# Down matrices by output block, loaded behind each feed-forward stage's last gate/up slab

## The chip, the cores and the metric

The kernel runs on all 8 cores of one Trainium2 chip. Each core runs the same program on 1024 tokens of its own: cores 0 and 4 take the two sample sequences, the other six share the sixteen prompt sequences. Nothing passes between cores. The metric is the device time in microseconds of the slowest core; lower is better. A page of the profile and a trace come from one profiled execution, shown for its slowest core, core 0.

## What is computed

Two layers. Each is a half-step feed-forward block, a mixer and a second half-step feed-forward block, with a modulated RMS norm in front of each and a gated addition behind it. The change touches the feed-forward blocks only:

```
def swiglu(h, w_gate, w_up, w_down):
    return (jax.nn.silu(h @ w_gate) * (h @ w_up)) @ w_down

x = x + 0.5 * gate * swiglu(hh, ffn_gate, ffn_up, ffn_down)
```

with a model width of 1024 and a hidden width of 2816 = 22 x 128. Shift, scale and gate of every norm come from SiLU(cond) @ w_ada, a matrix of 1024 x 9216 for each layer.

## The kernel before

There are four feed-forward stages, `fi` = 0 to 3, and two mixers: stage 0, mixer 0, stage 1, stage 2, mixer 1, stage 3. Activations lie with features on partitions; the 1024 tokens are two halves `t` of 512 columns.

**A stage on TensorE.** The gate/up phase goes over 44 pairs (hidden block `f` of 128, half `t`). A pair is 16 matmuls of 128x128 by 128x512 at L381 (`mm8`): eight for the gate, eight for the up product. ScalarE takes SiLU of the first into `SG`, VectorE multiplies both into `HID`. A gate/up slab in SBUF holds two hidden blocks, so a slab serves four pairs, and a stage has eleven, `("f", fi, 0)` to `("f", fi, 10)`. The down phase then goes over t = 0, 1 and eight output blocks `d`: 22 matmuls at L455 add up in PSUM bank 4 or 5, by turns, and VectorE adds the gated result to `X` (L1061, `X<-pp,COEF,X`) and raises `s_xup`. Two banks mean that block g starts only when the `X` update of block g - 2 is done: `q.wait_ge(s_xup, g - 1)` (L450). Before the down phase of the kernel before, one wait stands for the whole down matrix: `q.wait_ge(s_wd, 16 * NG * (fi + 1))`.

**Modulation slabs in the same stages.** The columns of `w_ada` come in slabs of the same size. In stages 1 to 3, and in the gate/up phase of stage 0, VectorE multiplies a slab by SiLU(cond) and adds up its eight parts (`ada_add`, L1107: one `SCR<-RING,SCF` at L1065 and seven at L1061), between its other work, and TensorE adds over partitions afterwards (`ada_sum`, L400 and L401). The table `ADA_DN` puts some of these slabs into the down phase:

```
ADA_DN = {0: {0: (0, 8), 2: (0, 9), 4: (0, 6), 6: (0, 7)},
          1: {0: (1, 4), 3: (1, 5)},
          2: {0: (1, 11), 3: (1, 14)},
          3: {}}
```

In stages 1 and 2, `ada_add` waits for its slab behind the `X` update of block 0 (and of block 3, for the second slab). VectorE is in order, so the `X` update of block 1 is queued behind that wait. In stage 0 the four slabs are used by TensorE itself (L391) behind blocks 0, 2, 4 and 6.

**The loads.** All weights are f32 in HBM and bf16 in SBUF, and POOL issues them, which makes them one queue (q0). Slabs go through a ring `RING` of four slots; a list `LOADS` fixes their order and `SLOT` their slots, and `load` (L1503) waits until the slot's last user is done (`given_up`): `up_mm` for TensorE's gate/up products, `ada_sum` for VectorE's sums, `ada_mm` for TensorE's modulation products. A slab is 128 partitions x 4096 elements, 1 MiB in SBUF. The down matrix has its own place `WD`, [128, 22, 1024]; the kernel before loads it in eleven pieces of two hidden blocks, 512 KiB each (`load_down`, L1519 to L1527), between the stage's gate/up slabs (`ffn`, L1529). In mixer 0 `WD` is scratch, and in mixer 1 it holds the DFT tables; so the down loads of stages 1 and 3 wait for the mixer's last use, and those of stage 2 for stage 1's last down block (`s_dn` 32).

Of the kernel before, what the change touches and what calls it, by code (L numbers as in the profile page):

```python
# [8 lines left out]
BF16 = mybir.dt.bfloat16  # L9
# [3 lines left out]
D = 1024  # L13
T = 1024
DFF = 2816
NF = 22
NG = 11
# [94 lines left out]
def ffn_uses(fi):  # L112

    out = []
    for p, (f, t) in enumerate(PAIRS[fi]):
        if f % 2 == 0 and t == 0:
            out.append(("f", fi, f // 2))
        if p in ADA_GU[fi]:
            out.append(("a",) + ADA_GU[fi][p])
    return out + [("a",) + ADA_DN[fi][p] for p in sorted(ADA_DN[fi])]  # L120
# [49 lines left out]
def build():  # L170
# [3 lines left out]
    def din(name, shape, dt=F32):  # L174
        return nc.dram_tensor(name, list(shape), dt, kind="ExternalInput").ap()
# [4 lines left out]
    xin = din("xin", [2, 128, 8, 512])  # L180
    par_d = din("par", [128, NPAR])
    wgu_d = din("wgu", [4, NG, 128, 16, 256])
    wdn_d = din("wdn", [4, 128, NF, D])
    wada_d = din("wada", [2, 18, 128, 8, 512])
    win_d = din("win", [5, 128, 8, 512])
    wout_d = din("wout", [2, 2, 128, 8, 512])
# [13 lines left out]
    def sb(name, shape, dt):  # L200
        return es.enter_context(nc.sbuf_tensor(name, list(shape), dt))
# [1 line left out]
    X = sb("X", [128, 2, 8, 512], F32)  # L203
    H = sb("H", [128, 8, T], BF16)
    HID = sb("HID", [128, NF, T], BF16)
    WD = sb("WD", [128, NF, D], BF16)
    RING = sb("RING", [128, SLOTS, 16, 256], BF16)
    SCR = sb("SCR", [128, 30 * 512], BF16)
    ONESB = sb("ONESB", [128, 128], BF16)
# [11 lines left out]
    PS = [PP[i // 2][:, (i % 2) * 512:(i % 2) * 512 + 512] for i in range(8)]  # L221
# [10 lines left out]

    scr = SCR[:]
    hid = HID[:].rearrange("p f t -> p (f t)")
    wdr = WD[:].rearrange("p f t -> p (f t)")


    SQ = view(scr, 0, [8, 512], BF16)
# [42 lines left out]
    def sem(name):  # L281
        return es.enter_context(nc.semaphore(name))

    def tk(t):
        return slice(t * 512, (t + 1) * 512)
# [28 lines left out]
    def wm(jj, j):  # L314
# [3 lines left out]
    s_par, s_sb2, s_cs, s_ft, s_bd = sem("par_in"), sem("sbias_in"), sem("cs1_in"), sem("dft_in"), sem("bd_in")  # L318
    s_x = [sem("x_in0"), sem("x_in1")]
    s_ring = [sem(f"ring_in{i}") for i in range(SLOTS)]  # L320
    s_wd = sem("wd_in")
    s_ctx = sem("ctx_in")

    s_dsu, s_asu, s_one = sem("dve_setup"), sem("act_setup"), sem("v_ones")
# [4 lines left out]
    s_gm, s_um, s_sg, s_hid, s_dn, s_xup = (sem("gate_mm"), sem("up_mm"), sem("silu"), sem("hid"),  # L329
                                            sem("down_mm"), sem("x_ffn"))  # L330
# [40 lines left out]
    def pe_program(e):  # L371
        q = Eng(e)

        def filled(use):
            q.wait_ge(s_ring[SLOT[use]], FULL[use])

        def mm8(out, wv, cols, t, done, rows=None):
            for k in range(8):
                if rows is not None:
                    q.wait_ge(s_h, rows + k + 1)  # L380
                ins = e.matmul(out, wv[:, k, cols], H[:, k, tk(t)], start=k == 0, stop=k == 7)  # L381
            ins.then_inc(done, 1)

        def ada(l, s):
            n = ADA_N[l, s]
            filled(("a", l, s))
            q.wait_ge(s_adad, n)
            w = slab(("a", l, s))
            for cc in range(4):
                for k in range(8):  # L390
                    ins = e.matmul(PS[ADA_PS.get((l, s), 7)][:, cc:cc + 1], w[:, k, cc * 128:(cc + 1) * 128], SC[:, k:k + 1],  # L391
                                   start=k == 0, stop=k == 7)
            ins.then_inc(s_adam, 1)

        def ada_sum(l, s):

            q.wait_ge(s_adv, 10 * ADAV.index((l, s)) + 10)
            q.wait_ge(s_adad, ADA_N[l, s])
            for cc in range(4):
                e.matmul(PS[7][:, cc:cc + 1], ADH[:, cc * 128:(cc + 1) * 128], ONESB[:, 0:1], start=True, stop=False)  # L400
                ins = e.matmul(PS[7][:, cc:cc + 1], ADL[:, cc * 128:(cc + 1) * 128], ONESB[:, 0:1], start=False, stop=True)  # L401
            ins.then_inc(s_adam, 1)

        def ss(b, c):

            if c == 0 and b >= 2:
                q.wait_ge(s_rs, 2 * (b - 2) + 1)
            if c == 0 and b % 2 == 1:
                q.wait_ge(s_adad, ADA_BEFORE[b])
            q.wait_ge(s_sq, 8 * b + c + 1)  # L410
            e.matmul(PS[6 + b % 2], ONESB[:], SQ[:, c, :], start=c == 0, stop=c == 7).then_inc(s_ss, 1)  # L411

        def ss_added(b):

            q.wait_ge(s_rs, 2 * (b - 2) + 1)
            if b % 2 == 1:
                q.wait_ge(s_adad, ADA_BEFORE[b])
            q.wait_ge(s_sqa, 7 * ADDED.index(b) + 7)
            e.matmul(PS[6 + b % 2], ONESB[:], SQS, start=True, stop=True).then_inc(s_ss, 1)

        def ffn(fi):
            l, sub = fi // 2, (fi % 2) * 2
            b1 = NORM[l, sub] + 1
            for p, (f, t) in enumerate(PAIRS[fi]):
                pair = fi * NP + p
                filled(("f", fi, f // 2))
                w = RING[:, SLOT["f", fi, f // 2]]
                cols = slice((f % 2) * 128, (f % 2) * 128 + 128)
                pg = (pair % 2) * 2
                q.wait_ge(s_sg, pair - 1)  # L430
                mm8(PS[pg], w[:, 0:8], cols, t, s_gm, 8 * (b1 - 1 + t))
                if p == 0 and fi in (1, 3):
                    for c in range(6, 8):
                        ss(b1, c)
                q.wait_ge(s_hid, pair - 1)
                mm8(PS[pg + 1], w[:, 8:16], cols, t, s_um)
                if p == 4 and fi == 0:
                    for c in range(8):
                        ss(b1, c)
                if p == 0 and fi == 2:  # L440
                    ss_added(b1)
                if p - 6 in ADA_GU[fi]:
                    q.wait_ge(s_rs, 2 * b1 + 1)
                    ada_sum(*ADA_GU[fi][p - 6])
            q.wait_ge(s_wd, 16 * NG * (fi + 1))
            nb = NORM[(0, 1) if fi == 0 else (1, 0) if fi == 1 else (1, 1)] if fi < 3 else None
            for t in range(2):
                for d in range(8):
                    g = fi * 16 + t * 8 + d
                    q.wait_ge(s_xup, g - 1)  # L450
                    if fi == 1 and g < 18:
                        q.wait_ge(s_ox, 16)
                    for f in range(NF):
                        q.wait_ge(s_hid, fi * NP + POS[fi][f, t] + 1)
                        ins = e.matmul(PS[4 + g % 2], WD[:, f, d * 128:(d + 1) * 128], HID[:, f, tk(t)],  # L455
                                       start=f == 0, stop=f == NF - 1)
                    ins.then_inc(s_dn, 1)
                    if fi < 3:
                        if t == 0 and fi == 0 and d in ADA_DN[fi]:
                            ada(*ADA_DN[fi][d])  # L460
                        if t == 0 and fi > 0 and d - 4 in ADA_DN[fi]:
                            ada_sum(*ADA_DN[fi][d - 4])
                        if d == 0 and t == 1:
                            ss_added(nb)
# [1035 lines left out]
    def pool_program(e):  # L1500
        q = Eng(e)
# [14 lines left out]
                src, dst = wout_d[use[1], use[2]], slab(use)  # L1516
            e.dma_start(out=dst, in_=src).then_inc(s_ring[s], 16)  # L1517

        def load_down(fi, i):  # L1519

            if fi == 1:
                q.wait_ge(s_yb, 4)
            elif fi == 2:
                q.wait_ge(s_dn, 32)
            elif fi == 3:
                q.wait_ge(s_fm, 26)
            e.dma_start(out=WD[:, 2 * i:2 * i + 2, :], in_=wdn_d[fi][:, 2 * i:2 * i + 2, :]).then_inc(s_wd, 16)  # L1527

        def ffn(fi):  # L1529
            for use in ffn_uses(fi):  # L1530
                load(use)
                if fi == 0 and use[0] == "f" and 3 <= use[2] < 8:
                    for i in ((0, 1, 2, 3), (4, 5), (6, 7), (8, 9), (10,))[use[2] - 3]:
                        load_down(fi, i)
                    if use[2] == 7:
                        e.dma_start(out=BD[:], in_=bd_d).then_inc(s_bd, 16)
                if fi > 0 and use[0] == "f" and 1 <= use[2] < 10:
                    for i in ((0,), (1,), (2,), (3,), (4,), (5,), (6,), (7, 8), (9, 10))[use[2] - 1]:
                        load_down(fi, i)

        for use in ada_uses(ADA_PRO):
            load(use)
# [42 lines left out]
        for h in range(2):  # L1585
            e.dma_start(out=Vz[:, 8:10].rearrange("p a j f -> p (a j) f")[:, :, h * 128:h * 128 + 64],
                        in_=cv_d[h]).then_inc(s_ctx, 16)
# [155 lines left out]
def make_in_maps(inputs, cores):  # L1743
    f = lambda a: np.asarray(a, dtype=np.float32)
    ca = np.ascontiguousarray
    consts = _consts()

    def tiled(w, n):

        return ca(w.reshape(8, 128, -1, n).transpose(2, 1, 0, 3))  # L1750
# [4 lines left out]
    shared = {"cs1": consts["cs1"]}  # L1755
    wgu = []
    for l in range(2):
        for k in ("ffn1", "ffn2"):
            g, u = tiled(f(inputs[k + "_gate"])[l], 256), tiled(f(inputs[k + "_up"])[l], 256)
            wgu.append(np.concatenate([g, u], axis=2))  # L1760
    shared["wgu"] = ca(np.stack(wgu))
    shared["wdn"] = ca(np.stack([f(inputs[k + "_down"])[l].reshape(NF, 128, D).transpose(1, 0, 2)
                                 for l in range(2) for k in ("ffn1", "ffn2")]))
    shared["wada"] = ca(np.stack([tiled(f(inputs["w_ada"])[l], 512) for l in range(2)]))
    w = f(inputs["w_in"])[0]
# [33 lines left out]
    for c in cores:  # L1799
        m = dict(shared)  # L1800
        p = par0.copy()
# [51 lines left out]
```

## Time and profile before

| | |
|---|---|
| median of 3 runs | 1309.03 us (1308.01 to 1309.87) |
| the profiled execution's own time | 1308.38 us |
| its span on core 0, first to last instruction | 1306.8 us |
| spans of the eight cores | 1300.3 to 1306.8 us |
| TensorE busy | 1199.9 us (92%) |
| VectorE, ScalarE, POOL busy | 557.6, 418.1, 118.7 us |
| moved by the load queue q0 | 121.12 MB in 22096 packets |

All times in the views count from the span's start. The profiled execution's own time stands 1.6 us above its span, which is what lies around the instructions. A timeline row has its start, its length, engine, line, operation and operands, the number of instructions, and in brackets the idle time before it with what ended it. "MATMUL ... x16" in one row is a merged run of instructions; a few records are missing from a trace, so a full pair can stand as x15.

### The profile page before, as it was taken

To read this page: it belongs to the slowest core of one execution; us is meant where nothing else is said; L and a number is where in the kernel's file an instruction comes from. 1 tells how busy PE (TensorE), PEld (TensorE's weight loads), DVE (VectorE), ACT (ScalarE), POOL (GpSimd) and SP (SyncE) were. 2 spreads that over 40 slices of the span, in tenths; PEclk is the share of its full clock that TensorE was granted. 3 is DMA by queue.
4 is the path that set the end of the run, shared out by engine and by line. 5 is a ranking of instruction groups with operands and counts; after the bars stand their busy time and mean duration, and the time that the engine had idled before them with its cause. 6 is when DMAs were issued, how large, how long until landed. Compare 5 with 4: busy or idle time off the path is not lost.

```text
span 1306.8 us, 17368 instructions; the slowest of 8 cores (1300.3 to 1306.8 us)
## 1 busy us (share of the span) xinstructions
PE 1199.9 (92%) x6301; PEld 560.8 (43%) x6414; DVE 557.6 (43%) x840; ACT 418.1 (32%) x598; POOL 118.7 (9%) x170
## 2 busy tenths in 40 slices
PE   1599999999796689999899999999997999999998
PEld 1244444444342344444344444444444444444444
DVE  1133412345985665355536434445634353422111
ACT  3351111237775875411111341111134253111100
POOL 1001000012351010001100000100000000010000
PEclk8799999999897889999999999999997999999999
DMA  9979977415425278699991069999316335993011
GB/s 185 201 113 162 172 115 112 76 17 102 104 47 89 57 121 150 92 140 153 170 153 33 1 98 153 152 171 146 71 33 169 58 61 94 154 157 68 17 57 57
DMA packets 27938, 139.75 MB, mean 107 GB/s; under 512 B 5072, under 2 KB 5328, under 8 KB 15952
## 3 DMA queue, kind: packets, MB, share of 16 engines
q0 software_dynamic: 22096, 121.12, 57.9%
q1 hardware_dynamic: 5760, 17.52, 4.0%
q8 instruction: 53, 0.87, 0.3%
q14 instruction: 29, 0.24, 0.1%
HBM read 251.33 MB, written 8.40 MB: 199 GB/s over the span
## 4 chain that ended last, share of the span: by engine, by line
PE 80%; DMA 8%; ACT 4%; DVE 3%; issue 3%; POOL 0%; DVEq 0%; ACTq 0%; POOLq 0%
PE pp L381 43%; PE pp L455 23%; DMA RING<-wgu 6%; PE pp L484 4%; DMA RING<-wada 2%; PE pp L758 2%; ACT SCR L821 2%; PE pp L645 1%; PE pp L622 1%; PE pp L554 1%; PE pp L533 1%; PE pp L508 1%; PE pp L628 1%; ACT HID L821 1%; ACT H L821 1%
## 5 line engine op out<-in xcount | busy, mean ns | idle before, releaser
L381 PE MATMUL pp<-H,RING 128*128 128x512 bf16 x2821 | 629.9, 382 | 20.4 <-DMA RING<-wgu 10.5
L381 PEld LDWEIGHTS pp<-H,RING 128*128 128x128 bf16 x2880 | 281.7, 98 | 360.2 <-issue 31.2
L821 ACT ACTIVATE SCR<-pp 128x512 f32<-128x512 f32 (+1 forms) x226 | 150.5, 667 | 517.6 <-PE pp L381 470.6
L455 PE MATMUL pp<-HID,WD 128*128 128x512 bf16 x1378 | 303.8, 379 | 1.7
L1058 DVE TENSOR_TENSOR HID<-SCR,pp 128x512 bf16<-128x512 f32 x176 | 120.9, 687 | 360.8 <-PE pp L381 355.4
L455 PEld LDWEIGHTS pp<-HID,WD 128*128 128x128 bf16 x1408 | 137.2, 98 | 164.2
L1061 DVE SCALAR_TENSOR_TENSOR X<-pp,COEF,X 128x512 f32<-128x512 f32 x96 | 71.9, 751 | 215.6 <-PE pp L455 191.5
L821 ACT ACTIVATE SCR<-X 128x512 bf16<-128x512 f32 (+1 forms) x96 | 58.8, 625 | 217.1 <-DVE X L1061 187.2
L1061 DVE SCALAR_TENSOR_TENSOR SCR<-RING,SCF,SCR 128x512 f32<-128x512 bf16 x133 | 99.6, 749 | 8.7 <-DVE SCR L1061 0.5
L821 ACT ACTIVATE H<-SCR,MOD,COEF 128x512 bf16<-128x512 f32 x96 | 71.7, 805 | 20.2 <-DVE MOD L1058 13.8
L1058 DVE TENSOR_TENSOR SCR<-X,SCR 128x512 f32<-128x512 f32 x96 | 62.2, 687 | 20.9 <-ACT SCR L821 19.3
L1517 POOL DMA_DIRECT2D RING<-wgu x44 | 23.5, 534 | 386.7 <-PE pp L381 252.3
L391 PE MATMUL pp<-SC,RING 128*128 128x1 bf16 x544 | 16.4, 164 | 35.0 <-DMA RING<-wada 31.5
L1517 POOL DMA_DIRECT2D RING<-wada x36 | 20.0, 556 | 313.3 <-PE pp L381 229.9
L622 PE MATMUL pp<-RING,SB 128*128 128x256 bf16 (+1 forms) x160 | 25.1, 290 | 23.4 <-DVE HID L1343 12.2
L1058 DVE TENSOR_TENSOR SCR<-SCR 128x512 f32<-128x512 f32 (+1 forms) x61 | 41.9, 686 | 4.8 <-ACT SCR L821 2.5
L484 PE MATMUL pp<-H,RING 128*128 128x512 bf16 x158 | 39.3, 379 | 0.2
L645 PE MATMUL pp<-SCR,HID 128*128 128x256 bf16 (+1 forms) x224 | 34.2, 283 | 0.3 <-DVE HID L1058 0.3
L1527 POOL DMA_DIRECT2D WD<-wdn x44 | 23.5, 538 | 114.5 <-PE pp L455 76.1
L821 ACT ACT_TABLE_LOAD x22 | 28.2, 1283 | 16.6 <-PE pp L411 5.1
L391 PEld LDWEIGHTS pp<-SC,RING 128*128 128x128 bf16 x544 | 16.1, 99 | 37.9 <-issue 36.3
L554 PE MATMUL pp<-H,RING 128*128 128x512 bf16 x124 | 31.3, 389 | 0.5 <-issue 0.2
(108 smaller groups left out, 645.3 us busy)
## 6 DMA issues: line engine op xcount, KB each, us to landing
RING<-wgu POOLq DMA_DIRECT2D x44, 1024.0 KB, 15.5
RING<-wada POOLq DMA_DIRECT2D x36, 1024.0 KB, 12.2
WD<-wdn POOLq DMA_DIRECT2D x44, 512.0 KB, 17.6
RING<-win POOLq DMA_DIRECT2D x5, 1024.0 KB, 10.0
X<-xin SPq DMA_DIRECT2D x2, 2048.0 KB, 15.3
RING<-wout POOLq DMA_DIRECT2D x4, 1024.0 KB, 10.7
yout<-X SPq DMA_DIRECT2D x16, 256.0 KB, 2.0
RING<-btab POOLq DMA_DIRECT2D x4, 896.0 KB, 9.5
```

Source lines behind the costliest of these rows:

```text
L381: ins = e.matmul(out, wv[:, k, cols], H[:, k, tk(t)], start=k == 0, stop=k == 7)
L391: ins = e.matmul(PS[ADA_PS.get((l, s), 7)][:, cc:cc + 1], w[:, k, cc * 128:(cc + 1) * 128], SC[:, k:k + 1], start=k == 0, stop=k == 7)
L455: ins = e.matmul(PS[4 + g % 2], WD[:, f, d * 128:(d + 1) * 128], HID[:, f, tk(t)], start=f == 0, stop=f == NF - 1)
L484: ins = e.matmul(PS[OUT_PS[o]], w[:, k, (d % 4) * 128:(d % 4) * 128 + 128], mixed_rows(l, k, t), start=k == 0, stop=k == 7)
L554: ins = e.matmul(PS[QK_PP[u] * 2 + half], w[:, k, c0:c0 + 128], H[:, k, tk(t)], start=k == 0, stop=k == 7)
L622: e.matmul(S[:, h, a, cols], SB2[:, own, :], tb[:, h, var, e0 + cols.start:e0 + cols.stop], start=a == 0 and i == 0, stop=False)
L645: ins = e.matmul(PS[4 + ci % 2][:, h * 256 + cols.start:h * 256 + cols.stop], Vz[:, jt, j, h * 64:h * 64 + 128], EB[n % 3][:, h, a, cols], ...
L758: ins = e.matmul(PP[i % 2][:, tk(part)], AB[:, tt, g, part * 128:(part + 1) * 128], tab[:, tt, tk(tb)], start=tt == 0, stop=tt == 7)
L821: return e.activation(out=out, in_=in_, func=func, **kw)
L1058: return e.tensor_tensor(out=out, in0=in0, in1=in1, op=op)
L1061: return e.scalar_tensor_tensor(out=out, in0=in0, scalar=scalar, in1=in1, op0=op0, op1=op1)
L1517: e.dma_start(out=dst, in_=src).then_inc(s_ring[s], 16)
```

## The change

The down matrix is laid out by output block: in HBM [8, 128, 22, 128] for each stage, in SBUF `WD` [128, 8, 22, 128]. A load is now one output block `d` for all 22 hidden blocks, 704 KiB in SBUF, with one semaphore for each block. All eight are issued in one go, right behind the issue of the stage's last gate/up slab, and block `d` of the down phase waits for its own load. Stage 2's loads wait for the stage 1 block (of t = 1) that last read the same place. `BD`, the mixer's block-diagonal weights, stays behind stage 0's down loads.

```diff
-    wdn_d = din("wdn", [4, 128, NF, D])
+    wdn_d = din("wdn", [4, 8, 128, NF, 128])
-    WD = sb("WD", [128, NF, D], BF16)
+    WD = sb("WD", [128, 8, NF, 128], BF16)
-    s_wd = sem("wd_in")
+    s_wd = [sem(f"wd_in{d}") for d in range(8)]
...
-            q.wait_ge(s_wd, 16 * NG * (fi + 1))
             for t in range(2):
                 for d in range(8):
                     q.wait_ge(s_xup, g - 1)
+                    q.wait_ge(s_wd[d], 16 * (fi + 1))
-                        ins = e.matmul(PS[4 + g % 2], WD[:, f, d * 128:(d + 1) * 128], HID[:, f, tk(t)],
+                        ins = e.matmul(PS[4 + g % 2], WD[:, d, f, :], HID[:, f, tk(t)],
...
-        def load_down(fi, i):
+        def load_down(fi, d):
             elif fi == 2:
-                q.wait_ge(s_dn, 32)
+                q.wait_ge(s_dn, 25 + d)
-            e.dma_start(out=WD[:, 2 * i:2 * i + 2, :], in_=wdn_d[fi][:, 2 * i:2 * i + 2, :]).then_inc(s_wd, 16)
+            e.dma_start(out=WD[:, d], in_=wdn_d[fi, d]).then_inc(s_wd[d], 16)
...
                 load(use)
-                if fi == 0 and use[0] == "f" and 3 <= use[2] < 8:
-                    for i in ((0, 1, 2, 3), (4, 5), (6, 7), (8, 9), (10,))[use[2] - 3]:
-                        load_down(fi, i)
-                    if use[2] == 7:
+                if use == ("f", fi, 10):
+                    for d in range(8):
+                        load_down(fi, d)
+                    if fi == 0:
                         e.dma_start(out=BD[:], in_=bd_d).then_inc(s_bd, 16)
-                if fi > 0 and use[0] == "f" and 1 <= use[2] < 10:
-                    for i in ((0,), (1,), (2,), (3,), (4,), (5,), (6,), (7, 8), (9, 10))[use[2] - 1]:
-                        load_down(fi, i)
```

POOL at the end of stage 1's loads, before (`RING<-wgu` is a gate/up slab, `RING<-wada` a modulation slab, `WD<-wdn` a down load; the second `wgu` row is the stage's last slab, the two `wada` behind it are (1, 4) and (1, 5), and stage 2's first slabs follow):

```order
L1527 DMA WD<-wdn 128x2048 x2
L1517 DMA RING<-wada 128x4096
L1517 DMA RING<-wgu 128x4096
L1527 DMA WD<-wdn 128x2048 x2
L1517 DMA RING<-wgu 128x4096
L1517 DMA RING<-wada 128x4096 x2
L1517 DMA RING<-wgu 128x4096 x2
```

and the same place now:

```order
L1517 DMA RING<-wgu 128x4096
L1517 DMA RING<-wada 128x4096
L1517 DMA RING<-wgu 128x4096 x2
L1527 DMA WD<-wdn 128x2816 x8
L1517 DMA RING<-wada 128x4096 x2
L1517 DMA RING<-wgu 128x4096 x3
```

Nothing of the down matrix stands between the gate/up slabs any more; its eight loads stand between the last slab and the two modulation slabs of the down phase.

POOL at the end of stage 2's loads, before, with what each issue waits for (the third row is stage 2's last gate/up slab, the `wada` rows behind it are (1, 11), (1, 14) and the three of mixer 1):

```order
L1527 DMA WD<-wdn 128x2048 x2
L1517 DMA RING<-wada 128x4096 [waits up_mm]
L1517 DMA RING<-wgu 128x4096 [waits up_mm]
L1517 DMA RING<-wada 128x4096 [waits ada_sum]
L1517 DMA RING<-wada 128x4096 [waits up_mm]
L1517 DMA RING<-wada 128x4096 [waits ada_sum]
```

and now:

```order
L1517 DMA RING<-wada 128x4096 [waits up_mm]
L1517 DMA RING<-wgu 128x4096 [waits up_mm]
L1527 DMA WD<-wdn 128x2816 [waits down_mm] x8
L1517 DMA RING<-wada 128x4096 [waits ada_sum]
L1517 DMA RING<-wada 128x4096 [waits up_mm]
L1517 DMA RING<-wada 128x4096 [waits ada_sum]
```

Here too the eight loads stand ahead of the slab (1, 11).

VectorE at the start of stage 2's down phase (the first row is the last `HID` product, `X<-pp,COEF,X` the `X` update of blocks 0, 1 and 2, `SCR<-RING,SCF` the products of slab (1, 11)):

```order
L1058 TENSOR_TENSOR HID<-SCR,pp 128x512 [waits silu,up_mm]
L1061 SCALAR_TENSOR_TENSOR X<-pp,COEF,X 128x512 [waits coef,down_mm]
L1065 TENSOR_SCALAR SCR<-RING,SCF 128x512 [waits ring_in0,ada_sum]
L1061 SCALAR_TENSOR_TENSOR SCR<-RING,SCF,SCR 128x512 [waits ada_sum] x2
L1061 SCALAR_TENSOR_TENSOR X<-pp,COEF,X 128x512 [waits down_mm]
L1061 SCALAR_TENSOR_TENSOR SCR<-RING,SCF,SCR 128x512 [waits ada_sum] x3
L1061 SCALAR_TENSOR_TENSOR X<-pp,COEF,X 128x512 [waits down_mm]
```

The change moves nothing on VectorE: the wait for the slab (`ring_in0`) stands ahead of the `X` update of block 1, before and now.

## Rows read from the trace of the kernel before

**Rows 1.** The page: busy time of the engines, and the chain's share by engine.
```profile
PE 1199.9 (92%) x6301; PEld 560.8 (43%) x6414; DVE 557.6 (43%) x840; ACT 418.1 (32%) x598; POOL 118.7 (9%) x170
...
PE 80%; DMA 8%; ACT 4%; DVE 3%; issue 3%; POOL 0%; DVEq 0%; ACTq 0%; POOLq 0%
```

**Rows 2.** Waits of TensorE, whole span: us in total, times, longest us.
```profile
PE pp L381 <- DMA RING<-wgu: 10.5, 6, 5.0
```

**Rows 3.** Timeline of TensorE: the gate/up phases of stages 0 and 1.
```profile
136.53 5.77 PE L381 MATMUL pp<-H,RING 128*128 128x512 bf16 x25 [1.27 <-DMA RING<-wgu]
...
619.97 13.97 PE L381 MATMUL pp<-H,RING 128*128 128x512 bf16 x63 [0.51 <-DMA RING<-wgu]
...
634.33 13.97 PE L381 MATMUL pp<-H,RING 128*128 128x512 bf16 x62 [0.20 <-DMA RING<-wgu]
...
644.68 3.62 PE L381 MATMUL pp<-H,RING 128*128 128x512 bf16 x15
653.26 5.30 PE L381 MATMUL pp<-H,RING 128*128 128x512 bf16 x16 [4.96 <-DMA RING<-wgu]
```

**Rows 4.** Windows: length, busy time of five engines, PEclk, DMA share, GB/s.
```profile
613.00:671.20 58.20, 52.24 (x252) 23.48 (x255) 29.53 (x49) 8.56 (x15) 6.24 (x11) 0.97 1.00 168
1144.70:1191.20 46.50, 46.29 (x221) 21.12 (x223) 12.35 (x20) 7.76 (x13) 4.77 (x9) 1.00 0.94 153
653.20:657.00 3.80, 3.74 (x10) 1.40 (x11) 0.00 (x0) 0.28 (x1) 0.00 (x0) 0.55 1.05 174
```

**Rows 5.** Timeline of TensorE: starts of the down phases of stages 0 to 3.
```profile
205.79 4.91 PE L455 MATMUL pp<-HID,WD 128*128 128x512 bf16 x22
210.54 0.94 PE L391 MATMUL pp<-SC,RING 128*128 128x1 bf16 x32
...
682.97 17.21 PE L455 MATMUL pp<-HID,WD 128*128 128x512 bf16 x77
...
912.99 22.18 PE L455 MATMUL pp<-HID,WD 128*128 128x512 bf16 x100
...
1227.67 12.68 PE L455 MATMUL pp<-HID,WD 128*128 128x512 bf16 x57
```

**Rows 6.** Timeline of POOL: last gate/up slab of each stage, modulation slabs behind it.
```profile
151.24 0.53 POOL L1517 DMA_DIRECT2D RING<-wgu  x1 [11.21 <-PE pp L381]
...
644.25 0.53 POOL L1517 DMA_DIRECT2D RING<-wgu  x1 [8.17 <-DVE SCR L1061]
...
885.66 0.53 POOL L1517 DMA_DIRECT2D RING<-wgu  x1 [13.29 <-PE pp L381]
887.97 0.53 POOL L1517 DMA_DIRECT2D RING<-wada  x1 [1.78 <-DVE SCR L1061]
...
1172.91 0.54 POOL L1517 DMA_DIRECT2D RING<-wgu  x1 [12.22 <-PE pp L381]
```

**Rows 7.** DMA issues, single ones at 634.5, 885.7, 860.7, 861.2 us: KB, us to landing.
```profile
RING<-wgu POOLq DMA_DIRECT2D x1, 1024.0 KB, 18.5
...
RING<-wgu POOLq DMA_DIRECT2D x1, 1024.0 KB, 10.1
...
WD<-wdn POOLq DMA_DIRECT2D x1, 512.0 KB, 18.3
...
WD<-wdn POOLq DMA_DIRECT2D x1, 512.0 KB, 20.6
```

**Rows 8.** Timeline of VectorE: start of stage 2's down phase.
```profile
918.00 0.75 DVE L1061 SCALAR_TENSOR_TENSOR X<-pp,COEF,X 128x512 f32<-128x512 f32 x1 [4.06 <-PE pp L455]
918.67 0.48 DVE L1065 TENSOR_SCALAR SCR<-RING,SCF 128x512 f32<-128x512 bf16 x1
919.25 1.61 DVE L1061 SCALAR_TENSOR_TENSOR SCR<-RING,SCF,SCR 128x512 f32<-128x512 bf16 x2
922.75 0.75 DVE L1061 SCALAR_TENSOR_TENSOR X<-pp,COEF,X 128x512 f32<-128x512 f32 x1 [1.89 <-PE pp L455]
...
927.50 0.75 DVE L1061 SCALAR_TENSOR_TENSOR X<-pp,COEF,X 128x512 f32<-128x512 f32 x1 [1.63 <-PE pp L455]
```

More of the change, by code:

```diff
@@ L234, in build @@
     hid = HID[:].rearrange("p f t -> p (f t)")
-    wdr = WD[:].rearrange("p f t -> p (f t)")
+    wdr = WD[:].rearrange("p d f n -> p (d f n)")
     SQ = view(scr, 0, [8, 512], BF16)
@@ L1761, in make_in_maps @@
     shared["wgu"] = ca(np.stack(wgu))
-    shared["wdn"] = ca(np.stack([f(inputs[k + "_down"])[l].reshape(NF, 128, D).transpose(1, 0, 2)
+    shared["wdn"] = ca(np.stack([f(inputs[k + "_down"])[l].reshape(NF, 128, 8, 128).transpose(2, 1, 0, 3)
                                  for l in range(2) for k in ("ffn1", "ffn2")]))
```

## The prediction, made before the changed kernel had run

> **What bounds the kernel now.** I read the page first [rows 1]: TensorE is busy 92% of the span and holds 80% of the chain that ended last. So an edit of loads can take away only what TensorE waits for, and adds whatever new wait it makes. Next its waits by releaser [rows 2]: 10.5 us at six places go to gate/up slabs. The timeline shows where. Two of the places are stage 0's first slabs, issued ahead of the first down load of the same in-order queue, and stay. The other four [rows 3] are 1.27 us in stage 0 and 0.51, 0.20 and 4.96 us in stage 1. In the 58 us around the last of them the queue is full: DMA share 1.00 at 168 GB/s [rows 4]. The slab that ends the 4.96 us was issued at 634.5 and took 18.5 us [rows 7], because down loads and modulation slabs were ahead of it. Stages 2 and 3 have no such wait.
>
> Third, what the two windows of a down phase look like: when the stage's last gate/up slab is issued [rows 6], and when the down phase starts [rows 5]. The distances are 54.6 us in stage 0 (151.24 to 205.8), 38.7 in stage 1 (644.25 to 682.97), 27.3 in stage 2 (885.66 to 912.99) and 54.8 in stage 3 (1172.91 to 1227.67). All eight down loads now have to go through the queue in that time, and what is issued behind them comes later still.
>
> **What the change removes.** Eleven loads between the gate/up slabs of each stage. The bytes stay the same (8 x 704 KiB = 11 x 512 KiB), so only their place changes. The slabs land earlier, and the four waits go: 1.27 + 0.51 + 0.20 + 4.96 = 6.9 us. Behind the 4.96 us wait, 16 matmuls took 5.30 us where the pair before took 3.62, and the granted clock of 653.2 to 657.0 is 0.55 on average, that is, mostly the 1.2 GHz level, after TensorE had stood still [rows 3, 4]. That is another 1.7 us. Removed: 8.6 us, 7.4 of it in stage 1. Nothing new is late there: the 58 us of the full queue carried 9.8 MB, of which five down loads were 2.6; that room is now free.
>
> **Issues and waits that cost nothing.** POOL issues 32 loads instead of 44, at 0.53 us each [rows 6]; POOL is busy 9% [rows 1]. TensorE gets eight waits for one; seven of them stand at block boundaries that mostly have a wait on `X` already, and I take them at nothing; if the cover of running matmuls failed they would be 28 short waits. The weights that TensorE reads are 128 columns in a row, before and now. Stage 2's loads no longer hold POOL up until stage 1's down phase ends, but the slab behind them was not waited for by TensorE, so nothing is gained.
>
> **The price of a load in the full queue.** At 168 GB/s [rows 4] a slab (1,048,576 B) takes 6.24 us and a new down load (720,896 B) 4.29, eight 34.3. I take this row because it has the same kinds of loads with a full queue. A lower price: two down loads issued 0.52 us apart in stage 2 landed 20.6 and 18.3 us after their issue [rows 7], so 2.8 us apart, 186 GB/s: 3.9 a load and 5.6 a slab. A higher one: 153 GB/s in stage 3 [rows 4]: 4.7 and 6.85.
>
> **The new wait.** Not the down blocks themselves. In stage 2 the last gate/up slab lands 10.1 us after its issue [rows 7], at 895.8; the down load of block 0 then lands at 900.1, 13 us ahead of its block, and each next one 4.29 us later, while a block takes 4.75 (the `X` updates at 918.00, 922.75, 927.50 [rows 8]). They stay ahead to the end.
>
> What is late is behind them in the queue: slab (1, 11), issued at 888.0 in the kernel before, now behind eight loads. It lands at 895.8 + 34.3 + 6.2 = 936.3. VectorE wants it at 918.67, behind block 0's `X` update [rows 8]. VectorE stands there 17.6 us, and queued behind the wait is the `X` update of block 1. Block 3 uses the same PSUM bank and waits for that update; it would have started at 912.99 + 3 x 4.75 = 927.2. After the landing come about 0.2 us (a slab that landed at 653.0 started TensorE at 653.26 [rows 3, 7]), three parts of the slab (918.67 to 920.86: 2.2) and the `X` update (0.75): 939.4. TensorE loses 12.2 us. The second slab, (1, 14), lands 6.2 us after the first, before block 3's `X` update, and costs nothing more.
>
> In stage 1 the same: the last slab is issued 0.7 us earlier than before, at 643.5, and lands at 653.6; down loads until 687.9; slab (1, 4) at 694.1, `X` of block 1 at 697.2 (3.1 later, as above). The down phase starts 7.4 us earlier, at 675.6, so block 3 would start at 689.9. TensorE loses 7.3 us, all but what the stage had won. Each of the two stalls is longer than the 4.96 us that lowered the clock, so each gets 1.7 us more, as measured there; nothing to 3.4 is possible.
>
> In stage 0 the four slabs are used by TensorE directly. The last gate/up slab is issued 1.3 us earlier and lands at about 160, the down loads until 194.3, `BD` (half a slab) at 197.4, the slab for block 0 at 203.6; TensorE wants it at 210.5 - 1.3 = 209.2 [rows 5]. No wait, with 5.6 us to spare, and the next slab comes 6.2 us later while it is used two blocks later. Stage 3 has no modulation slab in its down phase, and its loads end at about 1217, while the phase starts at 1227.7.
>
> **The sum.** -8.6 + 7.3 + 12.2 + 2 x 1.7 = +14.3 us. Against the profiled execution's own 1308.4 us (which stands 0.65 below the median of the three runs) that is **1322.7 us**. With the lower price, stage 2's stall is 8.3 us (932.4 + 3.1 - 927.2), stage 1's 3.4 (690.2 + 3.1 - 689.9): +6.5 with the clock, 1315, and 1312 without it. With the higher one they are 16.2 and 11.4, and with 3.4 us for each lowered clock the sum is +26: 1334.
>
> **The rivals.**
>
> (a) Faster: the slabs are in time. The mechanism is the queue's rate alone. The stalls begin only where a slab lands later than 3.1 us before block 3 is due: 924.1 in stage 2, that is, 6.8 MB in 28.3 us, 241 GB/s; in stage 1 686.8, 206 GB/s. Above both only the 8.6 us saved remain: 1299.8. For it: the new rows are longer (5,632 B instead of 4,096 B), and a stretch of 174 GB/s exists [rows 4]. Against it: no row of this queue is near 206, and the eight cores burst at nearly the same moment. The Trainium skill, "DMA: Bandwidth & Descriptors", section "Anatomy of one DMA", puts the movement at bytes / 436e9: an estimate from it is 1.65 us a down load, and this rival would hold. The trace, at 168 GB/s with a share of 1.00, does not agree. Chance 0.08.
>
> (b) About the same: at 200 GB/s the nine loads take 34.1 us, and the stalls are 0.9 us in stage 1 and 5.8 in stage 2: -8.6 + 6.7, with 0 to 3.4 us for the clock, 1306.5 to 1309.9. It too needs a rate that no row of this queue has. Chance 0.05.
>
> (c) Slower still: the burst of eight cores pushes the queue under 153 GB/s, or stage 0's slab for block 0 misses its 5.6 us as well (its ten loads from 160 on then need more than 49 us, which begins at about 150 GB/s). Each further microsecond a load costs 18 us over the two stages: 1334 to 1345. Chance 0.07.
>
> **How the numbers follow.** The forecast, both modulation slabs late, has 0.80; its own range is 1312 to 1334. The range over all cases is 1310 to 1332: it leaves out (a), (c) and little more. A measurement of this kernel can tell about 0.2%, 2.6 us, from no change. Faster by more than that: (a) and a sliver of (b), 0.09. Within it: most of (b) and the lower edge of the forecast, 0.05. Slower: 0.86.
>
> **What would show it.** After the change, TensorE has no wait on gate/up slabs in stage 1, nor in stage 0 after its first three slabs; VectorE waits at L1065 on `RING<-wada` twice, some 13 us in stage 1 and 17 us in stage 2; TensorE stands still ahead of block 3 of both down phases, by 7 and 12 us, released by VectorE's `X` update, with the lower clock behind each; no wait on `WD<-wdn`. I am wrong if slab (1, 11) lands within 37 us of the last gate/up slab's issue, if down loads land less than 3.5 us apart, or if TensorE waits for a down load itself.

## The result, and the profile after

The changed kernel takes 1327.35 us (median of 8 runs), the kernel before 1309.71 beside it: a ratio of 1.0134, 95% interval 1.0121 to 1.0146, so 1.2 to 1.5% slower. The profiled execution's own time is 1326.69 us (1308.38 before), its span 1325.2 us on core 0: +18.3 us where +14.3 was forecast. Some executions of either kernel are disturbed and run longer; the medians hold them, the ratios leave them out.

The page after, beside [rows 1]: busy time, the chain by engine, and the last section's median times from issue to landing.

```profile
PE 1202.3 (91%) x6301; PEld 561.3 (42%) x6414; DVE 557.3 (42%) x840; ACT 418.1 (32%) x598; POOL 112.2 (8%) x158
...
PE 76%; DMA 12%; ACT 4%; DVE 4%; issue 3%; POOL 1%; DVEq 0%; ACTq 0%; POOLq 0%
...
RING<-wgu POOLq DMA_DIRECT2D x44, 1024.0 KB, 10.5
RING<-wada POOLq DMA_DIRECT2D x36, 1024.0 KB, 13.0
WD<-wdn POOLq DMA_DIRECT2D x32, 704.0 KB, 28.5
```

TensorE's work is the same; its share of the chain falls from 80 to 76% and that of DMA rises from 8 to 12%. The gate/up slabs do land sooner, 10.5 us after their issue at the median; the page before has 15.5:

```profile
RING<-wgu POOLq DMA_DIRECT2D x44, 1024.0 KB, 15.5
```

The waits of TensorE and of VectorE after (who waits for what: us in total, times, longest), beside [rows 2]:

```profile
PE pp L455 <- DVE X L1061: 23.8, 2, 13.9
...
PE pp L381 <- DMA RING<-wgu: 7.7, 2, 5.4
...
DVE SCR L1065 <- DMA RING<-wada: 34.9, 2, 19.4
```

The 7.7 us on gate/up slabs are now two waits on stage 0's first slabs (the timeline below has them at 45.3 and 63.7 us). In their place stand two waits of the down phase, on VectorE's `X` update, and two waits of VectorE on a modulation slab. No wait of TensorE on a down load is there, on any of the eight cores.

The timeline of TensorE after: the two waits on stage 0's first slabs, the starts of the down phases, the start of stage 1's gate/up phase, and the two stalls, beside [rows 5].

```profile
45.32 16.11 PE L381 MATMUL pp<-H,RING 128*128 128x512 bf16 x62 [5.41 <-DMA RING<-wgu]
63.74 5.28 PE L381 MATMUL pp<-H,RING 128*128 128x512 bf16 x16 [2.31 <-DMA RING<-wgu]
...
205.66 4.91 PE L455 MATMUL pp<-HID,WD 128*128 128x512 bf16 x22
...
518.20 1.67 PE L381 MATMUL pp<-H,RING 128*128 128x512 bf16 x6
...
672.67 14.41 PE L455 MATMUL pp<-HID,WD 128*128 128x512 bf16 x64
696.98 12.13 PE L455 MATMUL pp<-HID,WD 128*128 128x512 bf16 x43 [9.90 <-DVE X L1061]
...
915.22 14.41 PE L455 MATMUL pp<-HID,WD 128*128 128x512 bf16 x65
943.55 11.73 PE L455 MATMUL pp<-HID,WD 128*128 128x512 bf16 x43 [13.92 <-DVE X L1061]
...
1245.99 4.26 PE L455 MATMUL pp<-HID,WD 128*128 128x512 bf16 x19
```

14.41 us are three blocks (some records are missing): each stall stands ahead of block 3 (blocks count from 0). With [rows 5], the starts of the down phases give the ledger of core 0:

| down phase of | before | after | difference | step |
|---|---|---|---|---|
| stage 0 | 205.8 | 205.7 | -0.1 | |
| stage 1 | 683.0 | 672.7 | -10.3 | -10.2 |
| stage 2 | 913.0 | 915.2 | +2.2 | +12.5 |
| stage 3 | 1227.7 | 1246.0 | +18.3 | +16.1 |
| span | 1306.8 | 1325.2 | +18.4 | +0.1 |

Stage 1 is won and then given back with more: the step of +12.5 is the stall of 9.90 and 2.6 us of lower clock, and the step of +16.1 is 13.92 and 2.2. Core 0, the slowest, has the longest stall of both stages: over the eight cores they are 6.6 to 9.9 us in stage 1 and 10.8 to 13.9 in stage 2.

The queue around both places, by the timeline of POOL and by single DMA issues (the slab issued at 640.75, (1, 4) at 645.42, the slab at 887.90, (1, 11) at 893.03), beside [rows 6, 7]:

```profile
640.75 0.53 POOL L1517 DMA_DIRECT2D RING<-wgu  x1 [8.89 <-DVE SCR L1061]
641.27 4.23 POOL L1527 DMA_DIRECT2D WD<-wdn  x8
645.42 0.70 POOL L1517 DMA_DIRECT2D RING<-wada  x1
...
887.90 0.53 POOL L1517 DMA_DIRECT2D RING<-wgu  x1 [13.29 <-PE pp L381]
888.42 4.22 POOL L1527 DMA_DIRECT2D WD<-wdn  x8
893.03 0.54 POOL L1517 DMA_DIRECT2D RING<-wada  x1 [0.39 <-issue]
```

```profile
RING<-wgu POOLq DMA_DIRECT2D x1, 1024.0 KB, 10.4
...
RING<-wada POOLq DMA_DIRECT2D x1, 1024.0 KB, 48.3
...
RING<-wgu POOLq DMA_DIRECT2D x1, 1024.0 KB, 10.8
...
RING<-wada POOLq DMA_DIRECT2D x1, 1024.0 KB, 46.9
```

The modulation slab, issued 5 us behind the last gate/up slab, takes 47 to 48 us, since eight down loads go first. It lands at 693.7 in stage 1 and 939.9 in stage 2. VectorE, by its timeline, the first row in stage 1 and the others in stage 2, beside [rows 8]:

```profile
693.86 0.48 DVE L1065 TENSOR_SCALAR SCR<-RING,SCF 128x512 f32<-128x512 bf16 x1 [15.42 <-DMA RING<-wada]
...
920.24 0.75 DVE L1061 SCALAR_TENSOR_TENSOR X<-pp,COEF,X 128x512 f32<-128x512 f32 x1 [4.06 <-PE pp L455]
940.43 0.49 DVE L1065 TENSOR_SCALAR SCR<-RING,SCF 128x512 f32<-128x512 bf16 x1 [19.44 <-DMA RING<-wada]
941.02 1.61 DVE L1061 SCALAR_TENSOR_TENSOR SCR<-RING,SCF,SCR 128x512 f32<-128x512 bf16 x2
942.54 0.75 DVE L1061 SCALAR_TENSOR_TENSOR X<-pp,COEF,X 128x512 f32<-128x512 f32 x1
```

In stage 2: block 0's update at 920.24, then 19.44 us of nothing, three parts of the slab, and only then block 1's update, which ends at 943.3; TensorE starts block 3 at 943.55. Block 1's sums had been ready since 924.7 (915.22 and two blocks of 4.75).

The windows of both bursts and of both stretches of lower clock (length, busy time of PE, PEld, DVE, ACT and POOL, PEclk, DMA share, GB/s), beside [rows 4]:

```profile
651.20:693.70 42.50, 35.67 (x170) 16.14 (x171) 9.49 (x15) 4.21 (x7) 1.76 (x3) 0.98 1.03 169
898.70:939.90 41.20, 30.77 (x148) 13.93 (x149) 8.00 (x13) 3.61 (x6) 1.58 (x3) 0.93 1.03 168
691.80:702.00 10.20, 5.02 (x12) 1.75 (x13) 7.49 (x11) 1.26 (x2) 0.00 (x0) 0.50 1.03 173
934.20:947.70 13.50, 4.15 (x10) 1.46 (x11) 6.75 (x11) 1.26 (x2) 0.00 (x0) 0.50 1.02 172
```

### The profile page after: what moved, and what is told of

Same layout as the page of the kernel before. It is cut to its first block, busy times and chain, and to the rows that moved or that the text cites. A ratio compares the mean times of both kernels' runs of the same rounds, so it can differ in the third digit from the quotient of the medians.

```text
span 1325.2 us, 17391 instructions; the slowest of 8 cores (1316.7 to 1325.2 us)
## 1 busy us (share of the span) xinstructions
PE 1202.3 (91%) x6301; PEld 561.3 (42%) x6414; DVE 557.3 (42%) x840; ACT 418.1 (32%) x598; POOL 112.2 (8%) x158
## 4 chain that ended last, share of the span: by engine, by line
PE 76%; DMA 12%; ACT 4%; DVE 4%; issue 3%; POOL 1%; DVEq 0%; ACTq 0%; POOLq 0%
PE pp L381 41%; PE pp L455 21%; DMA RING<-wada 9%; PE pp L484 3%; DMA RING<-wgu 2%; PE pp L758 2%; ACT SCR L821 2%; PE pp L645 1%; PE pp L622 1%; PE pp L554 1%; PE pp L533 1%; PE pp L628 1%; PE pp L508 1%; ACT H L821 1%; PE pp L391 1%
## 5 line engine op out<-in xcount | busy, mean ns | idle before, releaser
L455 PE MATMUL pp<-HID,WD 128*128 128x512 bf16 x1378 | 308.6, 383 | 25.5 <-DVE X L1061 23.8
L821 ACT ACTIVATE H<-SCR,MOD,COEF 128x512 bf16<-128x512 f32 x96 | 71.7, 804 | 20.7 <-DVE MOD L1058 14.3
L622 PE MATMUL pp<-RING,SB 128*128 128x256 bf16 (+1 forms) x160 | 25.3, 293 | 22.1 <-DVE HID L1343 12.2
L1058 DVE TENSOR_TENSOR WD<-WD 128x1024 f32<-128x1024 f32 x20 | 24.2, 1222 | 10.5 <-ACT WD L821 10.4
## 6 DMA issues: line engine op xcount, KB each, us to landing
RING<-wgu POOLq DMA_DIRECT2D x44, 1024.0 KB, 10.5
RING<-wout POOLq DMA_DIRECT2D x4, 1024.0 KB, 10.4
```

Of the source, the lines that this page charges most:

```text
L455: ins = e.matmul(PS[4 + g % 2], WD[:, d, f, :], HID[:, f, tk(t)], start=f == 0, stop=f == NF - 1)
L622: e.matmul(S[:, h, a, cols], SB2[:, own, :], tb[:, h, var, e0 + cols.start:e0 + cols.stop], start=a == 0 and i == 0, stop=False)
L821: return e.activation(out=out, in_=in_, func=func, **kw)
L1058: return e.tensor_tensor(out=out, in0=in0, in1=in1, op=op)
```

## The experiments

The theory: the new down loads are in time, but the modulation slab behind them is not, and VectorE, in order, holds the `X` update of the next block behind that slab. The rival: the new layout itself (longer rows, one semaphore a block, late blocks) costs the time. The first four experiments ran on one chip and the last four on another; each ratio is to the kernel before on the same chip, which takes 1314.06 us on the one and 1311.81 on the other. So a time in microseconds is compared within a chip, and a ratio across them.

**e1_slabs_first.** The slabs of the down phase ahead of the down loads.

```diff
-                if use == ("f", fi, 10):
+                if use == ("f", fi, 10) and fi in (0, 3):
                     for d in range(8):
                         load_down(fi, d)
...
+                if fi in (1, 2) and use[0] == "a" and use[1:] in ADA_DN[fi].values():
+                    n = sorted(ADA_DN[fi]).index(min(d for d in ADA_DN[fi] if ADA_DN[fi][d] == use[1:]))
+                    for d in range(4 * n, 4 * n + 4):
+                        load_down(fi, d)
```

> The changed kernel, with one thing moved: in stages 1 and 2 the first modulation slab of the down phase is issued right behind the last gate/up slab, then the down loads of blocks 0 to 3, the second modulation slab, and blocks 4 to 7. Theory (the stalls come from the slab that stands behind eight down loads, with block 1's X update queued behind it on VectorE): both stalls of TensorE (9.9 and 13.9 us) and the lowered clock behind them (2.6 and 2.2) go, 28.6 us less than the change: about 1298.5 us, 0.8% under the kernel before. At 4.34 us a down load and 6.48 a slab, stage 2's block 4 lands only about 1 us ahead of its turn, so up to 3 us of new waits on WD are possible. Rival (the new layout with its longer rows and eight waits, or late down blocks as such, cost the time): 1322 to 1330 us.

Measured: 1301.18 us, ratio 0.9907 (0.989 to 0.9923). The timeline of TensorE on its slowest core, core 3, over the end of stage 1 and the starts of both down phases:

```profile
650.60 17.43 PE L381 MATMUL pp<-H,RING 128*128 128x512 bf16 x80
668.07 7.07 PE L381 MATMUL pp<-H,RING 128*128 128x512 bf16 x32
674.97 23.91 PE L455 MATMUL pp<-HID,WD 128*128 128x512 bf16 x110
...
904.99 23.91 PE L455 MATMUL pp<-HID,WD 128*128 128x512 bf16 x110
```

110 matmuls are five blocks without a gap in either stage. Both stalls are gone, VectorE has no wait on a modulation slab at L1065, and the kernel beats both others: the same layout and the same late loads, only the order of ten issues in each of two stages differs. The rival, which wanted 1322 or more, is out. The time is 2.7 us over my 1298.5, but on this chip the kernel before takes 4.4 us more too; by the ratio the gain is 0.93% where 0.8% was forecast. Of the new waits on `WD` that seemed possible there is one, 0.5 us in stage 2 on core 1.

**e2_spread.** The new layout and its waits, the loads back between the gate/up slabs.

```diff
-                if use == ("f", fi, 10):
-                    for d in range(8):
+                if fi == 0 and use[0] == "f" and 3 <= use[2] < 8:
+                    for d in ((0, 1, 2), (3, 4), (5,), (6,), (7,))[use[2] - 3]:
                         load_down(fi, d)
...
+                if fi > 0 and use[0] == "f" and 1 <= use[2] < 9:
+                    load_down(fi, use[2] - 1)
```

> The changed kernel's layout, its eight loads and its eight waits, but the loads spread between the gate/up slabs as before (stages 1 to 3: one behind each of slabs 1 to 8; stage 0 behind slabs 3 to 7). Theory (place, not layout): no stall in the down phases, the four waits on gate/up slabs are back, 1307 to 1312 us, the same as the kernel before. Rival (layout, row length or the eight waits cost): over 1316 us.

Measured: 1313.85 us beside 1314.06, ratio 1.0002 (0.9989 to 1.0016); the time lies above my 1312 because this chip's kernel before does too. No stall stands in a down phase, and of the four waits on gate/up slabs three are back on the slowest core, 2.42 us in stage 0, 3.03 and 0.94 in stage 1. Layout, row length and seven more waits cost nothing that can be measured, 0.16% at most by the interval; what counts in the change is the place of the loads.

**e3_late_old_layout.** The kernel before, with its eleven loads all behind the last gate/up slab.

```diff
-                if fi == 0 and use[0] == "f" and 3 <= use[2] < 8:
-                    for i in ((0, 1, 2, 3), (4, 5), (6, 7), (8, 9), (10,))[use[2] - 3]:
+                if use == ("f", fi, 10):
+                    for i in range(NG):
                         load_down(fi, i)
...
-                if fi > 0 and use[0] == "f" and 1 <= use[2] < 10:
-                    for i in ((0,), (1,), (2,), (3,), (4,), (5,), (6,), (7, 8), (9, 10))[use[2] - 1]:
-                        load_down(fi, i)
```

> The kernel before with its old layout, its eleven loads of 512 KiB and its single wait, all eleven issued behind the last gate/up slab. Theory (place alone makes the stalls): the same bytes stand ahead of the modulation slab, and TensorE waits for the whole matrix besides: some 15 us in stage 1 and 18 us in stage 2, after which the slab is in time, no wait on it of over 2 us: with the lowered clock and the 8 to 10 us saved at the gate/up slabs 1331 to 1340 us. Rival (the new layout makes the loss): 1298 to 1310 us.

Measured: 1338.79 us, ratio 1.0189 (1.0168 to 1.0209). The timeline of TensorE, core 2, at the start of both down phases:

```profile
690.28 1.87 PE L455 MATMUL pp<-HID,WD 128*128 128x512 bf16 x4 [15.37 <-DMA WD<-wdn]
...
941.50 4.85 PE L455 MATMUL pp<-HID,WD 128*128 128x512 bf16 x11 [19.14 <-DMA WD<-wdn]
```

The late place loses with the old layout too, and more: here TensorE waits for the whole matrix, 15.4 and 19.1 us, and behind that the slab is in time: VectorE has no wait on it at L1065. So the waits by block do their part in the change: they keep these two off.

**e4_slab_read_later.** The change, with VectorE reading the first slab one block later.

```diff
-          1: {0: (1, 4), 3: (1, 5)},
-          2: {0: (1, 11), 3: (1, 14)},
+          1: {1: (1, 4), 3: (1, 5)},
+          2: {1: (1, 11), 3: (1, 14)},
```

> The changed kernel, with VectorE reading the first modulation slab of the down phases of stages 1 and 2 one block later (behind block 1's X update and not block 0's), everything else as it is. Theory: block 1's update is free, block 2's is the one behind the wait, so each stall falls on block 4 and is a block, 4.75 us, shorter: about 5 and 9 us, 1317 to 1319 us. Rival (TensorE waits for loads or the queue, not for VectorE's order): 1325 to 1329 us.

Measured: 1320.66 us, ratio 1.0047 (1.0029 to 1.0066), where the change has 1.0134 and, measured again (e8), 1.0117: 9 to 11 us less by the ratios, where two blocks, 9.5 us, were forecast. The time itself is 1.7 us above my 1319, on a chip on which the kernel before is slower too. The timeline of TensorE, core 4, and of VectorE in stage 2:

```profile
673.60 19.16 PE L455 MATMUL pp<-HID,WD 128*128 128x512 bf16 x86
697.41 3.15 PE L455 MATMUL pp<-HID,WD 128*128 128x512 bf16 x7 [4.65 <-DVE X L1061]
...
910.93 19.16 PE L455 MATMUL pp<-HID,WD 128*128 128x512 bf16 x87
938.94 1.01 PE L455 MATMUL pp<-HID,WD 128*128 128x512 bf16 x2 [8.86 <-DVE X L1061]
```

```profile
915.95 0.75 DVE L1061 SCALAR_TENSOR_TENSOR X<-pp,COEF,X 128x512 f32<-128x512 f32 x1 [4.06 <-PE pp L455]
920.69 0.75 DVE L1061 SCALAR_TENSOR_TENSOR X<-pp,COEF,X 128x512 f32<-128x512 f32 x1 [4.00 <-PE pp L455]
935.82 0.48 DVE L1065 TENSOR_SCALAR SCR<-RING,SCF 128x512 f32<-128x512 bf16 x1 [14.38 <-DMA RING<-wada]
```

Now four blocks run (19.16 us) and the stall stands ahead of block 4, 4.65 and 8.86 us long: about a block shorter, as the theory has it. Nothing in the queue was moved, and the slab takes 47.8 us to land in stage 1 and 46.9 in stage 2, as in the change (48.3 and 46.9). So it is VectorE's order that turns a late slab into a stall of TensorE.

**e5_stage1_spread, e6_stage2_spread.** e1_slabs_first with the loads of one stage spread again; the edit for stage 1 (stage 2: the same with the numbers exchanged):

```diff
-                if fi in (1, 2) and use[0] == "a" and use[1:] in ADA_DN[fi].values():
+                if fi == 1 and use[0] == "f" and 1 <= use[2] < 9:
+                    load_down(fi, use[2] - 1)
+                if fi == 2 and use[0] == "a" and use[1:] in ADA_DN[fi].values():
```

> The kernel of e1_slabs_first, but stage 1's eight down loads spread behind its gate/up slabs 1 to 8 again. Theory (the gain of late loads lies in stage 1's gate/up phase, where the full queue made slabs late): waits on gate/up slabs come back in stage 1 alone, 5 to 8 us slower than e1_slabs_first, a ratio to the kernel before of 0.994 to 0.998 where e1_slabs_first had 0.991. Rival (the gain comes from stage 0, or from all stages alike): 0.990 to 0.993.

> The kernel of e1_slabs_first, but stage 2's eight down loads spread behind its gate/up slabs 1 to 8 again. Theory (stage 2's gate/up slabs were never late, so late loads win nothing there): the same as e1_slabs_first within 2.6 us, ratio 0.989 to 0.993. Rival (every stage gains from late loads): 3 us or more slower, 0.994 or over.

Measured: e5 1306.93 us, ratio 0.9965 (0.995 to 0.998); e6 1299.36 us, ratio 0.9908 (0.9887 to 0.9929). The timeline of TensorE in e5, core 7, has the waits of stage 1 back:

```profile
619.88 15.66 PE L381 MATMUL pp<-H,RING 128*128 128x512 bf16 x64 [2.90 <-DMA RING<-wgu]
...
651.44 3.61 PE L381 MATMUL pp<-H,RING 128*128 128x512 bf16 x16 [1.64 <-DMA RING<-wgu]
```

e6 is 7.6 us faster (1306.93 - 1299.36, the two kernels on one chip), and stage 1's gate/up phase holds most of it: 161.3 us in e5 (518.2 to 679.5) and 154.5 in e6 (520.9 to 675.4), both on core 7. Stage 2 wins nothing: its gate/up phase takes 153.4 us in both, and in the kernel before and after. The other 0.35% between e5 and the kernel before, 4 to 5 us, is not settled. By the medians of the eight cores stage 0's gate/up phase takes 161.7 us before and 159.2 in e5, and stage 1's 162.0 and 160.5, so both seem to have a part; but whether these two traces come from one chip is not on record.

**e7_stage2_slabs_first.** The change, with the slabs ahead in stage 2 alone.

```diff
-                if use == ("f", fi, 10):
+                if use == ("f", fi, 10) and fi != 2:
...
+                if fi == 2 and use[0] == "a" and use[1:] in ADA_DN[fi].values():
...
```

> The changed kernel with the modulation slabs moved ahead in stage 2 alone; stage 1 stays as changed. Theory (the two stalls are separate, and stage 2's is the larger): stage 2's stall of 13.9 us and its lowered clock of 2.2 us go, 16 us less than the change, ratio 0.999 to 1.004; stage 1's stall of 8 to 10 us stays. Rival (a stall taken away in one stage comes back as a later wait): over 1.006.

**e8_change_again.** The change without an edit.

> The changed kernel itself, unedited, on the same chip as the other three, so that their differences need no second chip. Theory: ratio 1.011 to 1.016, stalls of 6 to 10 us in stage 1 and 10 to 14 us in stage 2 on every core. Rival (the first measurement was particular to its chip): within 1.005.

Measured: e7 1311.31 us, ratio 0.9998 (0.9987 to 1.0009); e8 1327.02 us, ratio 1.0117 (1.0095 to 1.0139). The waits of TensorE, e7 first, then e8:

```profile
PE pp L455 <- DVE X L1061: 9.1, 1, 9.1
```

```profile
PE pp L455 <- DVE X L1061: 22.6, 2, 13.4
```

15.7 us apart on one chip (1.2% by the ratios), where stage 2's stall and its clock were put at 16. The stalls add up; neither comes back elsewhere. In e8 every core has both stalls, 6.2 to 9.2 us in stage 1 and 10.9 to 13.8 in stage 2, so they were not particular to the first measurement.

## Why the prediction held, and where its sizes were off

**What is removed.** The waits on gate/up slabs went as forecast. Stage 1 from its first gate/up matmul to its down phase is 154.5 us after and 162.3 before (682.97 less a start at 520.68), 7.8 less where 7.4 were forecast; after, it is 154.5 on all eight cores. Stage 0's 1.27 us hardly show in the ledger, -0.1 at its end, because its first slab started TensorE at 45.3 instead of 43.5 in this execution. Another 2.4 us lie between stage 0's down phase and stage 1's start, and no step of mine has them. Nothing shows that the change made them: by the timelines of all cores this stretch takes 230.9 to 235.7 us before and 233.0 to 235.7 after, and core 0 happened to have 235.3 in the one and 233.0 in the other. So part of the total looks like luck. The stages themselves give -7.9 + 12.5 + 16.1 = +20.7 us, 6.4 more than the forecast +14.3, and these 2.4 us bring the span's difference down to the measured +18.4 (0.1 lies at the end).

**What costs nothing.** There is no wait on a down load and no new wait in stage 0 or stage 3. The second modulation slabs cost nothing either: they land at 699.8 and 946.1, and VectorE takes them at 705.7 and 951.9 without a wait. e2 confirms that eight waits and the layout are free.

**The slab behind the burst.** The mechanism and both places are as forecast: VectorE stands still at L1065 behind block 0's update, 15.4 us in stage 1 and 19.4 in stage 2, and TensorE ahead of block 3, by 9.90 and 13.92 us. I had 7.3 and 12.2, so the sizes were too small by 2.6 and 1.7 on core 0, though within what the eight cores show. The term that was mis-sized is the time at which the slab lands: in stage 1 mostly the price of the loads, in stage 2 as much the landing of the last gate/up slab. Eight loads and a slab were put at 40.5 us; they took 42.5 in stage 1 and 41.2 in stage 2, by landing (40.7 to 42.5 over all cores). The last gate/up slabs took 10.4 and 10.8 us to land, not 10.1 (7.9 to 10.8 over all cores, which is where most of the difference between cores comes from), and in stage 2 VectorE started 0.5 us after the landing, not 0.2.

The windows of the two bursts show 169 and 168 GB/s, the very rate that I took; the 6.82 MB of the nine loads, by landing in 42.5 us, are 160 GB/s. The window counts every packet that starts in it, 7.17 MB here, those of the loads behind too, so a rate of a window makes a burst's end a little too early.

**The clock.** I gave each stall 1.7 us, as behind the 4.96 us wait. The ledger has 2.6 and 2.2. The windows agree: in 10.2 and 13.5 us of a granted clock of 0.50, TensorE was busy for 5.0 and 4.2 us, and half of such time, 2.5 and 2.1 us, is lost.

**The rivals.** The rates that (a) and (b) needed, 206 to 241 and 200 GB/s, did not come. The Trainium skill, "DMA: Bandwidth & Descriptors", section "Anatomy of one DMA", gives bytes / 436e9 for the movement, an estimate of 1.65 us for a down load; the landings here are on average 4.5 and 4.3 us apart (36.1 and 34.7 us for the eight), so the measurement decides against it for these loads, which read twice the bytes that they write. The same page, section "Two DMAs through the same engine are not ordered", says that within one queue of one DMA engine descriptors start in order; the trace agrees, as on none of the eight cores did a load of this queue land ahead of one issued before it, and that order is what made the slab late. Rival (c), under 153 GB/s, did not come either: by landing the bursts ran at 160 and 165 GB/s, and stage 0's slab for block 0 was in time, landing at 205.9 where TensorE took it at 210.4. Of the three signs of being wrong two are clear: slab (1, 11) landed 52 us after the last gate/up slab's issue, and TensorE waited for no down load. The third, down loads less than 3.5 us apart, holds by the averages, but single ones lie 3.5 to 6.0 us apart in these two bursts, so one gap alone would have been a poor sign.

## What to carry to other kernels

Moving loads behind the one that is urgent frees the queue for what is ahead, but whatever is issued behind them pays: for each queue that a load is moved in, list what now stands behind it, when it lands, and which engine waits for it in order. Order a burst by the time of first use, not by what it belongs to: the modulation slab first and the blocks as they are used turned +1.3% into -0.9%. A wait that is moved off TensorE can come back as a wait of a neighbour engine, whose next instruction is the one that TensorE needs.

## What was not expected of the hardware

What a stall costs at the clock did not follow its length. In the change the granted clock was 0.50 from 691.8 to 702.0 us and from 934.2 to 947.7; TensorE had stopped at 687.1 and 929.6 and worked again from 697.0 and 943.55. So the clock was at the 1.2 GHz level before the work began, and 5.0 and 4.2 us of work ran at it. Before, behind the stall of 4.96 us, the clock was still at its full level when TensorE worked again at 653.26, and then low for 3.5 us of work (length, busy time of the engines, PEclk, DMA share, GB/s):

```profile
648.30:653.20 4.90, 0.00 (x0) 0.00 (x0) 1.84 (x3) 0.00 (x0) 0.77 (x1) 1.00 0.94 169
653.50:657.00 3.50, 3.50 (x10) 1.25 (x9) 0.00 (x0) 0.28 (x1) 0.00 (x0) 0.51 1.04 171
```

Half of the work at the low level is lost: 1.7 us behind 4.96, 2.5 behind 9.90 and 2.1 behind 13.92. The longest stall did not cost the most. What sets the difference is not shown.
